# Rows of the weights and of x stand 1 KB further apart in memory than their length

## The edit

The host appends 1 KB of zeros to each row of `ada1` and `wmid` (16 to 17 KB apart), of `win` (20 to 21 KB) and of `x` (8 to 9 KB). The transfers read the same bytes to the same places in SBUF, in the same order. Before, the transfers of `ada1`, `x` and ten of the twelve pieces of `wmid` read one unbroken stretch of memory; now each row is followed by a gap. The packed table, the sub-keys and the expert rows keep their layout.

```diff
+PITCH = 4096 + 256
+
+WIN_PITCH, X_PITCH = 2 * WEND + 256, 2 * D + 256
...
-            sp.dma_start(hn[:, :], x).then_inc(in_x, 16)
+            sp.dma_start(hn[:, :], x[:, 0:2 * D]).then_inc(in_x, 16)
...
-                    sp.dma_start(slot[:, :], ada1[n // 2]).then_inc(in_piece[n], 16)
+                    sp.dma_start(slot[:, :], ada1[n // 2, :, 0:4096]).then_inc(in_piece[n], 16)
...
-                    sp.dma_start(slot[:, WEND:], win[n // 2, :, WEND:]).then_inc(in_piece[n], 16)
+                    sp.dma_start(slot[:, WEND:], win[n // 2, :, WEND:2 * WEND]).then_inc(in_piece[n], 16)
...
-                    sp.dma_start(slot[:, 0:4096], wmid[n - 8]).then_inc(in_piece[n], 16)
+                    sp.dma_start(slot[:, 0:4096], wmid[n - 8, :, 0:4096]).then_inc(in_piece[n], 16)
...
+    win = np.concatenate([win, np.zeros((4, 128, WIN_PITCH - 2 * WEND), np.float32)], 2)
...
+    ada1, wmid = (np.concatenate([w, np.zeros((len(w), 128, PITCH - 4096), np.float32)], 2) for w in (ada1, wmid))
...
+        xr = np.concatenate([xr, np.zeros((128, X_PITCH - 2 * D), np.float32)], 1)
```

## The computation

```python
mod = (cond @ w_ada[i] + b_ada[i])[:, None, :]
shift1, scale1, gate1, shift2, scale2, gate2 = jnp.split(mod, 6, axis=-1)
h = _normalize(x) * (1.0 + scale1) + shift1
proj = h @ w_in[i] + b_in[i]
...
mix = jnp.concatenate([mix_a, mix_b], axis=-1) @ w_out[i] + b_out[i]
x = _layer_norm(DEEPNORM_ALPHA * x + (1.0 + gate1) * mix, ln1_gain[i], ln1_bias[i])
h = _normalize(x) * (1.0 + scale2) + shift2
ffn = _peer(h, w_peer_q[i], peer_subkeys[i], peer_u[i], peer_v[i])
x = _layer_norm(DEEPNORM_ALPHA * x + (1.0 + gate2) * ffn, ln2_gain[i], ln2_bias[i])
```

## Where the time went without the edit

| | |
|---|---|
| time, median of 3 runs | 252.97 us (252.9 to 253.88) |
| the profiled execution's own time | 253.18 us |
| its span (slowest of 8 cores) | 251.4 us (249.0 to 251.4) |
| PE busy | 155.0 us (62%) |
| DVE busy | 144.5 us (57%) |
| POOL / ACT busy | 67.5 / 49.0 us |
| bytes moved by DMA | 79.98 MB, mean 318 GB/s |

### Its profile

How to read it: one execution, slowest core, us unless ns; L and a number is a source line. 1 busy time by engine, 2 the same in 40 slices (tenths; PEclk the granted TensorE clock), 3 DMA queues, 4 the chain that set the end, 5 groups by cost and what they waited for, 6 DMA issues and landing times.

```text
span 251.4 us, 3065 instructions; the slowest of 8 cores (249.0 to 251.4 us)
## 1 busy us (share of the span) xinstructions
PE 155.0 (62%) x1178; PEld 89.6 (36%) x1178; DVE 144.5 (57%) x339; ACT 49.0 (19%) x99; POOL 67.5 (27%) x78
## 2 busy tenths in 40 slices
PE   5779999589876988899756450643333333333341
PEld 2248976467655774575424120000000000000010
DVE  0386468794978165615205998855454455454564
ACT  2242350503224032420213003100000000000030
POOL 1388530803308000000001740442223223340000
PEclk9999999979997797999997657555555555555555
DMA  6999999999999999999999999999999999999910
GB/s 166 300 312 311 353 330 346 344 332 326 364 334 341 349 334 340 336 339 334 347 338 344 328 352 338 321 323 352 344 343 330 339 353 330 349 344 336 326 74 21
DMA packets 9104, 79.98 MB, mean 318 GB/s; under 512 B 1017, under 2 KB 1145, under 8 KB 1922
## 3 DMA queue, kind: packets, MB, share of 16 engines
q1 hardware_dynamic: 4176, 46.19, 55.0%
q0 software_dynamic: 4896, 33.56, 39.0%
q10 hardware_dynamic: 18, 0.04, 0.1%
HBM read 79.65 MB, written 0.13 MB: 317 GB/s over the span
## 4 chain that ended last, share of the span: by engine, by line
DMA 40%; DVE 25%; PE 21%; issue 6%; ACT 5%; POOL 1%; SPq 0%; POOLq 0%; DVEq 0%; ACTq 0%
DMA experts<-peer_uv,ids 19%; DMA slot<-wmid 10%; DMA experts<-peer_uv,late_ids 9%; PE PS L840 7%; DVE acc L528 4%; DMA packed<-pack 3%; DVE experts L738 3%; PE PS L826 3%; DVE win_lo L534 2%; PE PS L896 2%; PE PS L818 2%; DVE hT_lo L578 2%; PE PS L1030 2%; PE PS L762 1%; ACT hnT L396 1%
## 5 line engine op out<-in xcount | busy, mean ns | idle before, releaser
L1030 PE MATMUL PS<-experts,wsel 128*32 128x256 f32 x256 | 34.6, 634 | 60.2 <-DVE wsel L741 57.7
L738 DVE CUSTOM_DVE_ANT_0 experts<-experts,PS 128x1024 f32<-128x1024 f32 x32 | 39.0, 1220 | 31.5 <-DMA experts<-peer_uv,ids 30.6
L358 POOL DMA_INDIRECT experts<-peer_uv,ids x30 | 28.3, 944 | 105.3 <-DVE ids L709 55.0
L1030 PEld LDWEIGHTS PS<-experts,wsel 128*32 128x32 f32 x256 | 6.5, 140 | 88.3 <-DVE wsel L741 88.3
L346 POOL TENSOR_TENSOR win_lo<-slot,win_hi 128x1024 fp32r<-128x1024 f32 x8 | 20.1, 2511 | 34.7 <-ACT win_hi L406 34.5
L840 PE MATMUL PS<-win_hi,hT_hi 128*128 128x512 f32 x48 | 22.5, 468 | 6.7 <-DVE win_lo L534 6.0
L896 PE MATMUL PS<-slot,csilr 128*32 128x256 f32 x256 | 19.0, 450 | 7.0 <-DMA slot<-wmid 7.0
L478 ACT ACTIVATE act_w<-dots 128x1 f32<-128x1 f32 x32 | 6.5, 203 | 81.5 <-DVE dots L738 81.5
L528 DVE SCALAR_TENSOR_TENSOR acc<-slot,csil,acc 128x512 f32<-128x512 f32 x28 | 21.1, 752 | 1.0
L840 PE MATMUL PS<-win_hi,hT_lo 128*128 128x512 f32 x48 | 21.4, 446 | 0.0
L840 PE MATMUL PS<-win_lo,hT_hi 128*128 128x512 f32 x48 | 21.1, 439 | 0.0
(11 more groups left out here) (194 smaller groups left out, 203.0 us busy)
## 6 DMA issues: line engine op xcount, KB each, us to landing
slot<-wmid SPq DMA_DIRECT2D x11, 2048.0 KB, 24.9
slot<-win SPq DMA_DIRECT2D x8, 1280.0 KB, 36.5
slot<-ada SPq DMA_DIRECT2D x4, 2048.0 KB, 33.1
slot<-wmid SPq DMA_DIRECT2D x2, 1024.0 KB, 22.7
hn<-x SPq DMA_DIRECT2D x1, 1024.0 KB, 7.3
skT<-skt SPq DMA_DIRECT2D x1, 512.0 KB, 24.0
experts<-peer_uv,ids POOLq DMA_INDIRECT x30, 24.1
packed<-pack SPq DMA_DIRECT2D x1, 436.0 KB, 8.6
```

Source lines behind the costliest of these rows:

```text
L358: pool.indirect_dma_start(expert(n), None, peer_uv, bass.IndirectOffsetOnAxis(ap=ids[:, n:n + 1], axis=0))\
L738: dve.tensor_tensor_reduce(out=u, in0=u, in1=PS[:, 2048:3072], scale=1.0, scalar=0.0, op0=ALU.mult, op1=ALU.add, accum_out=dots[:, n:n + 1 ...
L1030: last = mm(quad(2, 0, j), wsel3[:, n, :], expert_v(n)[:, QC * j:QC * j + QC], start=n == 0, stop=n == GATHERS - 1)
```

## Forecast, written ahead of the run

The prediction took the 16 DMA engines, at their own rate, as the bound. Up to 1.0 us early and some tenths at the start, against some tenths lost, were summed to about -0.2 us: 252.8 us, range 250.4 to 254.2.

## On the chip

Faster: a run takes 0.8% less time than it did.

| | before | after |
|---|---|---|
| time, median of 18 runs each | 253.22 us (252.24 to 254.2) | 251.18 us (250.69 to 253.42) |
| ratio, 95% interval | | 0.992 (0.9904 to 0.9936) |
| span of the profiled execution | 251.4 us (cores 249.0 to 251.4) | 249.2 us (247.4 to 249.2) |

The change makes the kernel 0.8% faster, 2.0 us.

What follows compares the result with a forecast made beforehand.

Steps and rivals of the forecast that it cites:

- That DMA bounds the kernel and a gain in the weights reaches the end: From 10 us on, 16 DMA engines 99 to 100% busy; gathers queue behind weights, so rate gains or losses pass on.
- That the packets and bytes stay as they were: Weight queue: the change moves no bytes, adds no transfer; 46.19 MB in 4,176 packets should keep that count.
- expected few tenths for rows that no longer form one stretch: Rows no longer forming one stretch of memory: a loss of some tenths of a us.
- That the rates are the engines' own, so that no layout can raise them: Weights at 342 and 337 GB/s, scattered expert rows at 336: read as the engines' own rates, not collisions of the pitch.
- The size of a gain from the early stretch, 1.0 us: Stretch from 10 to 30 us: its 323 GB/s raised to 340 would give back 1.0 us.
- The start did shorten by some tenths: First 8.62 us, the wait for the packed table behind x: might shorten by some tenths of a us.
- The sum of about -0.2 us: Whole kernel: early stretch and start gains, set against the loss for broken stretches, put at about -0.2 us.
- The other side, 250.2 us through 2% more rate on all the weights: All 46.19 MB of weights: held back by memory, not engines; 2% more rate gives 2.8 us, so 250.2 us.
- The forecast of 252.8 us: Whole kernel's predicted time, with 250.4 to 254.2 us in 8 of 10 cases.
- the likeliest case, a change of under 0.5%: Whole kernel: time within 0.5% of before, chance 0.58; faster by over 0.5% had 0.26, slower 0.16.

Runs made afterwards that it cites:

- second pair of traces: Kernel before, unchanged, and the whole change, unchanged, both run again on the second chip, each against the kernel before: ratios 1.0012 and 0.9938.

## Review

### Why the prediction was right in the path and wrong in what sets the rate

**The cause of the 2.0 us (253.22 to 251.18 us, ratio 0.992).** The weights' layout in device memory decides how long their packets wait and how evenly the 16 DMA engines advance. With the change the packets of `win` take 481.5 instead of 497.9 ns, worth 1,024 x 16.4 ns / 16 = 1.05 us for the 1,024 packets of a core, and the first 50 MB are in 1.0 us sooner. Most of the other 1.0 us comes at the end: the 16 engines go from all busy to the last gathered packet in 2.59 us instead of 4.03, and the last gathered packet, which all later work waits for, ends at 238.8 instead of 240.8 us. The whole change on a second occasion gave 0.9938 with 484.1 ns and 2.76 us, and the kernel before run against itself gave 1.0012 with 498.3 ns and 3.97 us.

**That DMA bounds the kernel and a gain in the weights reaches the end: right.** On core 7 the engines are 97 to 101% busy in every stretch from 10 to 200 us in both kernels (over 100% where packets overlap), and the end moved by as much as the last gather.

**That the packets and bytes stay as they were: right.** The weight queue has 4,176 packets and 46.19 MB in both. The expected few tenths for rows that no longer form one stretch did not show: the 11 issues of whole pieces of `wmid` kept their packets, and the mean time of the 16 KB packets of `ada1` and `wmid` is 771.9 ns after 768.0, worth 1,920 x 3.9 ns / 16 = 0.5 us. In the second pair of traces it is 771.3 after 769.7, worth 0.2 us, so a small loss may be there; it is not shown. In the first pair the packets of `win` and those of 16 KB together explain 0.6 of the 1.0 us that is gained by 50 MB, and the rest is open. (Eleven of the twelve pieces of `wmid` were unbroken stretches before, where the description of the change says ten.)

**That the rates are the engines' own, so that no layout can raise them: wrong.** This is the step that failed. It rested on regular rows at 342 and 337 GB/s and scattered ones at 336, and on the thought that scattered rows can't collide, so that equal rates must be the engines' ceiling. The packets themselves say otherwise. The fast packets of 16 KB, about half of them, take some 611 ns, 26.8 GB/s for an engine and 429 for sixteen, while the mean is 768 ns and the sum 340 GB/s: a fifth of the time of a "busy" engine goes beyond what its fast packets need. That the layout alone changes the time (ratio 0.9966 with the pieces moved, 1.0087 with rows of `win` 32 KB apart) puts this fifth down, at least in part, to memory or the way to it. So the DMA share of 1.00 is the share with a packet in flight, not the share at peak. The Trainium skill, page HBM Reference, section Specifications (TRN2), puts the share of a core at about 358 GB/s when both cores of a memory domain stream, and a core streaming alone at about 425 GB/s, bounded by its engines; the 340 and the 429 fit that, and no run here had a core alone.

What the windows hid is that the stretches mix `ada1` and `win`: 16 KB packets ran at 21.3 GB/s an engine (16,384 bytes / 768 ns), gathers of 8 KB at 21.4 (8,192 / 383.6), and those of `win` at 20.6 (10,240 / 497.9). After the change `win` has 21.3 too. Of the three kinds that carry most of the bytes one was slower, and it could be found in the records before; in the windows of 20 and 30 us that the prediction read it was not to be seen.

**The size of a gain from the early stretch, 1.0 us: right in size, and by luck.** I placed it at 10 to 30 us. That stretch went from 323 to 322 GB/s, but `win` runs up to some 65 us, and from 30 to 60 us the mean of all cores went from 336 to 342. The second 1.0 us, at the end of the gathers, was in no term of the sum. The start did shorten by some tenths, as forecast: in the mean of the cores the packed table had landed 7.12 instead of 7.30 us behind the first packet of `x`.

**The sum of about -0.2 us: wrong by its own terms.** A gain of 1.0 us, some tenths at the start and some tenths against them for broken stretches add up to about -1.0 us and not to -0.2. The 1.0 us went in with a weight that was not stated, because the rates were taken for the engines' own. The measured change is -2.0 us.

**The other side, 250.2 us through 2% more rate on all the weights: half right.** The layout in memory does hold the weights back, as it said. But only the packets of `win` got faster (3.3%), and those of 16 KB, 31 of the 46 MB, did not; the gain by 50 MB was 1.0 us and not 2.8. The forecast of 252.8 us lies 1.6 us above the 251.18 us. That the measured time lies within the range is owed to the range's width and not to the account: the likeliest case, a change of under 0.5%, did not happen.

**Which part of the layout does it.** Both that were tried. With the zeros behind each piece, so that pieces begin where they do after the change and rows stand as before, the kernel took 252.21 us, ratio 0.9966 (0.9944 to 0.9988); the whole change in the same rounds took 251.46 us. So where the pieces begin gives a part and the rows' distance another, each of about 0.3%. This 0.3% between two kernels (0.9957 to 0.9992) was measured once and is all that speaks for the rows' distance by itself. The layout shows at its plainest in a size that the change does not have: rows of `win` 32 KB apart cost 0.9% (1.0087, 1.0052 to 1.0122), rows 33 KB apart gained 0.4% (0.9963, 0.9939 to 0.9986). These two were measured on different chips, each against the kernel before there, and the intervals are far apart. Pieces of `win` then begin 4 and 4.125 MB apart, so whether the rows or the pieces do it is not shown. The Trainium skill, page DMA: Bandwidth & Descriptors, section Latency and other measured facts, has such a loss for row distances of 512 KB and more and its cure by a few KB of padding; these two runs agree in kind, if it is the rows, at a far smaller distance and with a smaller loss.

The evenness seems to go with `ada1` and `wmid`. In four of the five traces with these two tensors as before, the first and the last engine were 6.3 to 7.0 us apart at the last piece of `wmid`, and in the fifth, with rows of `win` 32 KB apart, 13.2 us; in all five with them moved, 4.4 to 5.2 us, the two with zeros behind the pieces among them. That this spread lives on through the gathers and sets the last 1.0 us is not shown: with `win` 33 KB apart it was 6.3 us, and yet the engines ran dry in 3.18 us, less than the 4.03 of before.

**What stays open.** The mechanism in memory was not measured; that rows or pieces at certain distances meet in the same part of memory is an inference from 32 against 33 KB. A rival stands untested: each of the five layouts other than the one with 32 KB took 0.3 to 0.8% off, so the old places may simply have been poor ones, and nearly any others would serve. How the gain divides between the tensors is not settled either: padding `win` alone gave 0.9942 and all but `win` 0.9938, with intervals of 0.005, on the slower chip, where the whole change was not run. The packets of `win` took 493.0 ns with their own rows moved there and 491.2 ns with all but theirs moved, so even that they gain by their own rows' distance is not shown. Both also moved where tensors and pieces begin.

### What to carry to other kernels

A DMA share of 1.00 says that packets are in flight, not that they run at the engines' pace: compare the mean time of a packet with that of its fastest fellows of the same size, and look for a kind of transfer whose bytes per ns lie under the others'. Where all cores stream at once, try rows and pieces a little further apart, above all where rows stand 32 KB apart; it costs nothing in bytes moved, but in this kernel it gave under a percent. Measure it against the unchanged kernel run a second time, since the effects are near what two loads of the same program differ by.

### What the runs showed of the hardware that was not expected

- 32 KB between rows of 20 KB made the kernel 3.3 us slower than 21 KB did on the same chip (258.87 and 255.58 us), with nearly the same mean time for a packet (495.6 and 493.0 ns). The loss went with unevenness: over the eight transfers of `win` the engines drifted from 2.5 to 13.3 us apart (2.0 to 3.5 with 21 KB) and stayed so to the last piece of `wmid`, and core 7 had a DMA share of 0.76 in a stretch that has 0.97 to 0.99 in every other trace, those of the same chip among them.
- Letting each piece of 2 or 2.5 MB begin 128 KB further behind the one before it, and the pieces that follow with it, with rows, packets and order unchanged, gave 0.9966 and 0.996 on two chips.
- The kernel before takes 253.2 us on one chip and 257.0 us on another. On the slower one the packets of 16 KB take 779 to 788 ns in the kernels with `win` at 20 or 21 KB, against 767 to 772 ns in all kernels on the faster.
